# A hybrid S5 / short-convolution diffusion step on 8 cores: nine x tiles updated in place, finer tracking of loads, prologue reordered

## The edit

- Seven x tiles (13, 14, 15, 0, 1, 2, 3) still go through `xst`, now four buffers, and `xpark`. The nine tiles 4 to 12 are loaded straight to their place in `xT` as soon as the part of `XS` there has been read (`home_fetch`), updated there, and neither stored nor read back. The GLU stage reads back only tiles 13 to 15, the output projection tiles 0 to 3.
- The two DMAs of a `ushB` or `ushC` load, of a strip table and of a `p_in` load write keys of their own, so that the second no longer waits for the first.
- In the prologue, inputs of four groups are loaded at the start, behind them all of x; the buffers of `p_in` are four and those of `sqP` two. The powers are built in three wide steps, `scond` comes after the sines, and the modulation of the first two vectors is taken from PSUM at the end.
- Eight `ada_tile` calls move from the u stage of layer 0 to its output projection. The first weights of mixer 1 and of both FFNs go to extra buffers `wex`. A scan step is booked at 1.2 instead of 1.07, so fewer of them fall among the convolution tiles and more among the half tiles.

```diff
...
-    xst = [Buf(P, "xst%d" % i, offH + 30720 + i * 6144, [128, NT], F32, 3) for i in range(3)]
+    xst = [Buf(P, "xst%d" % i, (offH + 30720 + i * 6144) if i < 3 else offM, [128, NT], F32, 3) for i in range(4)]
...
+    wex = [Buf(P, "wex%d" % i, offM + o, [128, 2048], BF16) for i, o in enumerate((12288, 34816, 16384, 20480))]
+    wst = wst + [b.t for b in wex]
+
+    def wload_extra(src, i):
+        wex[i].open()
+        P.dma("pool", wex[i][:], src, writes=wex[i].k())
+        return NWS + i
+
+    def wkey(s):
+        return ("ws", s) if s < NWS else wex[s - NWS].k()[0]
...
-    act(lambda e: e.activation(out=scond[:], in_=condT[:], func=AF.Silu), condT.k(), ["scond"])
...
         if i == 15:
+            if ada_pos[0] <= 32:
+                ada_late.append((l, v, b))
+            else:
+                ada_evac(l, v, b)
+
+    ada_late = []
+
+    def ada_evac(l, v, b):
             tt_op("dve", modT[:, l, v * 16:(v + 1) * 16, :], bank(b)[:, 0:32].rearrange("p (m g) -> p m g", g=2),
...
+    act(lambda e: e.activation(out=mag1[:], in_=lrdt[:], func=AF.Exp), kk("lrdt"), kk("mag1"))
     tt_op("dve", th[:], lamim[:], dtt[:], ALU.mult, lamim.k() + kk("dtt"), kk("th"))
 
...
-    for k in range(2, 9):
-        tt_op("dve", ta[:], K(crk, k - 1), K(crk, 1), ALU.mult, kk("crk"), kk("ta"))
-        tt_op("dve", tb[:], K(cik, k - 1), K(cik, 1), ALU.mult, kk("cik"), kk("tb"))
...
+    def KK(tabv, lo, n):
+        return tabv[:, lo * 128:(lo + n) * 128]
+
+    for lo, n in ((2, 1), (3, 2), (5, 4)):
+        br = K(crk, lo - 1).unsqueeze(1).to_broadcast([128, n, 128])
+        bi = K(cik, lo - 1).unsqueeze(1).to_broadcast([128, n, 128])
+        f3 = lambda v: v.rearrange("p (k x) -> p k x", k=n)
+        ra, rb, sc1, sc2 = f3(KK(crk, 1, n)), f3(KK(cik, 1, n)), f3(wide1[:, 0:n * 128]), f3(wide2[:, 0:n * 128])
+        tt_op("dve", sc1, ra, br, ALU.mult, kk("crk"), wide1.k())
+        tt_op("dve", sc2, rb, bi, ALU.mult, kk("cik"), wide2.k())
+        tt_op("dve", f3(KK(crk, lo, n)), sc1, sc2, ALU.subtract, wide1.k() + wide2.k() + kk("crk"), kk("crk"))
+        tt_op("dve", sc1, ra, bi, ALU.mult, kk("crk", "cik"), wide1.k())
+        tt_op("dve", sc2, rb, br, ALU.mult, kk("crk", "cik"), wide2.k())
+        tt_op("dve", f3(KK(cik, lo, n)), sc1, sc2, ALU.add, wide1.k() + wide2.k() + kk("cik"), kk("cik"))
...
-            self.inp = mk("in", [128, nu, 4, 64])
+            self.inp = [alloc("%s_in%d" % (tag, i), [128, nu, 4, 64], F32, nu) for i in range(2 * nb if nb > 1 else 1)]
...
     def prep_load(pp, l, gi):
-        b = pp.inp[gi % pp.nb]
+        b = pp.inp[gi % len(pp.inp)]
         for i in range(pp.nu):
-            P.dma("sp", b[:, i].rearrange("p a c -> p (a c)"), BC_d[l, gi * pp.nu + i], reads=b.k() if i else [], writes=b.k())
+            P.dma("sp", b[:, i].rearrange("p a c -> p (a c)"), BC_d[l, gi * pp.nu + i], writes=b.k(i))
...
     def ush_load(dst, mu):
-        P.dma("sp", dst[:, SMP], us_d[mu].rearrange("t (h g) c -> h t (g c)", g=8), reads=[("us", mu)], writes=dst.k())
-        P.dma("sp", dst[:, PRM], up_d[mu].rearrange("t (h g) c -> h t (g c)", g=8), reads=[("up", mu)] + dst.k(), writes=dst.k())
+        P.dma("sp", dst[:, SMP], us_d[mu].rearrange("t (h g) c -> h t (g c)", g=8), reads=[("us", mu)], writes=dst.k(0, 1))
+        P.dma("sp", dst[:, PRM], up_d[mu].rearrange("t (h g) c -> h t (g c)", g=8), reads=[("up", mu)], writes=dst.k(2))
...
             sd = strip_d[l, mu, hf]
             P.dma("pool", wst[st][:, hf * 512:hf * 512 + 512], bass.AP(sd.tensor, sd.offset + 7 * 64, [[960, 16], [-64, 8], [1, 512]]),
-                  reads=[("strip", l, mu, hf)] + ([("ws", st)] if hf else []), writes=[("ws", st)])
+                  reads=[("strip", l, mu, hf)], writes=[("wsb", st)] if hf else [("ws", st)])
...
-        P.add("pe", mm, reads=[("ws", sc), ("ws", st)] + us.k() + Xbf.k(), writes=uk(u))
+        P.add("pe", mm, reads=[("ws", sc), ("ws", st), ("wsb", st)] + us.k() + Xbf.k(), writes=uk(u))
...
     def mixer(l):
         x_src = x_d if l == 0 else xpark_d
-        slots = [wload(w_in[l, i], 2048) for i in range(4)]
+        slots = [wload_extra(w_in[l, i], i) if l else wload(w_in[l, i], 2048) for i in range(4)]
         for b in ub:
             b.open()
...
             u_store(mu)
-            if l == 0:
-                ada_tile()
-                ada_tile()
             bm = mu - 4
             b_phase(l, bm)
             ush_load(ushB[bm % 2], bm + 2)
...
-                st_["owe"] -= 2.2 if st_["done"] < 32 else 1.07
+                st_["owe"] -= 2.2 if st_["done"] < 32 else 1.2
...
 
-        def x_fetch(n):
-            if n < NKC:
-                P.dma("sp", xst[n % 3][:], x_src[n], reads=[("xpark", n)] if l else [], writes=xst[n % 3].k())
-
-        def x_put(n):
-            if n >= 0:
-                P.dma("sp", xpark_d[n], xst[n % 3][:], reads=xst[n % 3].k(), writes=[("xpark", n)])
-
-        def half_tile(n):
-            s = wload(w_out[l, n][:, 1024:2048], 1024)
+        away = (13, 14, 15, 0, 1, 2, 3)
+
+        def half_mm(dt_):
+            s = wload(w_out[l, dt_][:, 1024:2048], 1024)
             u = next_unit()
             mm_tile(s, 8, lambda k, tt: cvr[k][:, tsl(tt)], lambda k, tt: cvr[k].k(tt), u)
-            xs = xst[n % 3]
+            return u
+
+        def away_fetch(n):
+            if n < 7:
+                P.dma("sp", xst[n % 4][:], x_src[away[n]], reads=[("xpark", away[n])] if l else [], writes=xst[n % 4].k())
+
+        def away_put(n):
+            P.dma("sp", xpark_d[away[n]], xst[n % 4][:], reads=xst[n % 4].k(), writes=[("xpark", away[n])])
+
+        def away_tile(n):
+            u = half_mm(away[n])
+            xs = xst[n % 4]
             for g, sl, tts in ((1, SMP, (0, 1)), (0, PRM, (2,))):
                 dve(lambda e, g=g, sl=sl: e.scalar_tensor_tensor(
-                    out=xs[:, sl], in0=unit(u)[:, sl], scalar=modT[:, l, 32 + n, g:g + 1], in1=xs[:, sl],
+                    out=xs[:, sl], in0=unit(u)[:, sl], scalar=modT[:, l, 32 + away[n], g:g + 1], in1=xs[:, sl],
                     op0=ALU.mult, op1=ALU.add), uk(u, *tts) + xs.k(*tts) + [("modT", l, 2)], xs.k(*tts))
-            x_put(n - 1)
-            x_fetch(n + 2)
-        x_fetch(0)
-        x_fetch(1)
-        hn = 0
+            if n:
+                away_put(n - 1)
+                away_fetch(n + 3)
+        home = [4]
+
+        def home_fetch(end, most):
+            while home[0] < min(13, most) and (home[0] + 1) * NT * 4 <= end:
+                kc = home[0]
+                xT.open(kc * 3, kc * 3 + 1, kc * 3 + 2)
+                P.dma("sp", xT[:, kc, :], x_src[kc], reads=[("xpark", kc)] if l else [], writes=xk(kc))
+                home[0] += 1
+
+        def home_tile(kc):
+            u = half_mm(kc)
+            x_update(l, 2, kc, u, (0, 1))
+            x_update(l, 2, kc, u, (2,))
+        for n in range(4):
+            away_fetch(n)
         for hn in range(7):
-            half_tile(hn)
+            away_tile(hn)
             if hn < 4:
                 ush_load(ushC[hn], hn)
             steps(3.6)
         for _ in scan:
             pass
+        away_put(6)
         c_state(l, 0)
         c_state(l, 1)
         for mu in range(8):
             c_out(l, mu)
             if mu + 2 < 8:
                 c_state(l, mu + 2)
-            half_tile(7 + mu)
+            home_fetch((min(mu + 2, 7) + 1) * (XB // 8), mu + 7)
+            home_tile(4 + mu)
             if mu + 4 < 8:
                 ush_load(ushC[mu % 4], mu + 4)
             if mu >= 2:
                 ymix_load(mu - 2)
         ymix_load(6)
-        half_tile(15)
+        home_tile(12)
         ymix_load(7)
-        x_put(15)
         P.dma("sp", nst_d.rearrange("p (s l x) -> p s l x", s=2, l=2)[:, :, l, :], nst_sb[:].rearrange("p s g r -> p s (g r)"),
               reads=[("nst", m) for m in range(8)], is_output=True)
-        xt_next = [4]
-
-        def x_loads(n):
-            for _ in range(n):
-                if xt_next[0] < NKC:
-                    kc = xt_next[0]
-                    xT.open(kc * 3, kc * 3 + 1, kc * 3 + 2)
-                    P.dma("sp", xT[:, kc, :], xpark_d[kc], reads=[("xpark", kc)], writes=xk(kc))
-                    xt_next[0] += 1
         gcs.open()
         zc.open()
         glu.open()
...
             tt_op("dve", glu[:, m, :], t[:], ymix[m][:], ALU.mult, t.k() + ymix[m].k(), glu.k(m))
-            x_loads(2 if m % 2 else 1)
+            if m in (2, 4, 6):
+                kc = 12 + m // 2
+                xT.open(kc * 3, kc * 3 + 1, kc * 3 + 2)
+                P.dma("sp", xT[:, kc, :], xpark_d[kc], reads=[("xpark", kc)], writes=xk(kc))
             if l == 0:
                 ada_tile(96)
-        x_loads(12)
         xT.open(*range(12))
         for kc in range(4):
             P.dma("sp", xT[:, kc, :], xpark_d[kc], reads=[("xpark", kc)], writes=xk(kc))
@@ -1080,6 +1120,8 @@
...
         for n, dt_ in enumerate(list(range(4, NKC)) + list(range(4))):
```

(75 more changed lines are left out.)

## The computation

```python
def layer(x, cond, l, s0, on_grid):                 # two layers, D_MODEL 2048
    sh1, sc1, g1, sh2, sc2, g2 = modulation(cond, w_ada[l], b_ada[l])   # silu(cond) @ w_ada
    h = rms_norm(x, g_mix[l]) * (1.0 + sc1) + sh1
    z = h @ w_in[l]                                 # -> u, gb, gc, v (1024 columns each)
    # u: bidirectional S5 scan, 64 groups of 16 channels, 64 complex states each
    y = gelu(Re(C @ scan(a_bar, b_bar * u)) + d_skip * u)
    y_ssm = y * sigmoid(y @ w_glu)
    y_conv = gb * conv3(gc * v)
    x = x + g1 * (concat([y_ssm, y_conv]) @ w_out)
    h = rms_norm(x, g_ffn[l]) * (1.0 + sc2) + sh2
    return x + g2 * ((silu(h @ w_gate[l]) * (h @ w_up[l])) @ w_down[l])   # D_FF 5632
```

## Where the time went without the edit

| | before |
|---|---|
| time, median of 3 runs | 5079.27 us (5064.24 to 5117.91) |
| the profiled execution | 5067.1 us |
| its span on the slowest core (core 5) | 5065.1 us |
| TensorE matmul busy | 4383.4 us (87%) |
| VectorE busy | 1992.4 us (39%) |
| ScalarE busy | 765.0 us (15%) |
| GpSimd busy | 644.7 us (13%) |
| the chain that ended last | TensorE 73%, DMA 12%, VectorE 7%, issue 4%, SyncE's queue 2% |

### One profiled run, no edit

One profiled execution on the slowest core, in us unless ns is written; L12 is line 12 of the kernel. 1 busy time (PEld: TensorE's weight loads), 2 busy tenths in 40 slices (PEclk: granted clock), 3 DMA queues, 4 the chain that ended last, 5 costly groups with the idle time before them and its releaser, 6 DMA issues.

```text
span 5065.1 us, 64835 instructions; the slowest of 8 cores (5014.8 to 5065.1 us)
## 1 busy us (share of the span) xinstructions
PE 4383.4 (87%) x24136; PEld 2081.2 (41%) x24136; DVE 1992.4 (39%) x4054; ACT 765.0 (15%) x871; POOL 644.7 (13%) x908
## 2 busy tenths in 40 slices
PE   4666896577999999999998699767799999999996
PEld 3433443333444444444443244333344444444442
DVE  6552587225344333444232449832512212020205
ACT  2242101214000110000001420031400000000002
POOL 0001111122111011111113100012200000000004
PEclk9998998788999999999999899878899999999998
DMA  6626677782554445555545442477223233232324
GB/s 151 160 42 140 121 138 178 203 183 44 88 90 83 81 83 92 93 86 91 84 80 121 104 100 51 123 188 194 45 40 61 40 60 50 43 57 42 59 42 125
DMA packets 252339, 488.53 MB, mean 96 GB/s; under 512 B 99696, under 2 KB 144512, under 8 KB 252032
## 3 DMA queue, kind: packets, MB, share of 16 engines
q0 software_dynamic: 119040, 314.63, 37.2%
q1 hardware_dynamic: 132992, 169.77, 10.6%
HBM read 695.87 MB, written 82.05 MB: 154 GB/s over the span
## 4 chain that ended last, share of the span: by engine, by line
PE 73%; DMA 12%; DVE 7%; issue 4%; SPq 2%; ACT 1%; POOL 0%; DVEq 0%; POOLq 0%; ACTq 0%
PE psum_all L756 64%; PE psum_all L774 4%; DMA xpark_scratch<-xst 2%; SPq L163 2%; DMA wst<-w_in 2%; DVE sct L434 2%; DMA ushC<-us_scratch 1%; DMA wst<-w_down 1%; PE psum_all L483 1%; DVE p_tq L434 1%; DMA p_in<-BC_in 1%; DVE acc L734 1%; DMA wst<-w_gate 1%; PE psum_all L682 1%; DMA wst<-strip_scratch 1%
## 5 line engine op out<-in xcount | busy, mean ns | idle before, releaser
L756 PE MATMUL psum_all<-hT,wst 128*128 128x512 bf16 x10752 | 2384.7, 384 | 85.1 <-DMA wst<-w_in 41.2
L756 PEld LDWEIGHTS psum_all<-hT,wst 128*128 128x128 bf16 x10752 | 1054.1, 99 | 1372.0 <-issue 155.6
L756 PE MATMUL psum_all<-ff,wst 128*128 128x512 bf16 x4224 | 941.9, 384 | 50.0 <-DVE ff L434 24.8
L934 DVE SCALAR_TENSOR_TENSOR xT<-psum_all,modT,xT 128x1024 f32<-128x1024 f32 x608 | 602.8, 1015 | 577.0 <-PE psum_all L756 574.2
L434 DVE TENSOR_TENSOR ff<-stmp,psum_all 128x1536 bf16<-128x1536 f32 (+1 forms) x96 | 155.1, 1620 | 1564.7 <-PE psum_all L756 1531.1
L756 PEld LDWEIGHTS psum_all<-ff,wst 128*128 128x128 bf16 x4224 | 411.1, 99 | 554.3 <-issue 84.6
L1098 ACT ACTIVATE stmp<-psum_all 128x1536 f32<-128x1536 f32 x84 | 122.0, 1452 | 2104.3 <-PE psum_all L756 2094.4
L163 POOL DMA_DIRECT2D wst<-w_down x272 | 144.3, 531 | 1029.8 <-PE psum_all L756 756.1
L774 PE MATMUL psum_all<-hT,wst 128*128 128x512 bf16 x768 | 195.0, 420 | 82.6 <-ACT hT L743 77.7
L163 POOL DMA_DIRECT2D wst<-w_ada x192 | 101.6, 530 | 935.1 <-PE psum_all L483 791.0
L756 PE MATMUL psum_all<-cvr,wst 128*128 128x512 bf16 x768 | 183.7, 401 | 30.9 <-DVE sct L434 18.9
(11 more groups left out here) (176 smaller groups left out, 2951.8 us busy)
## 6 DMA issues: line engine op xcount, KB each, us to landing
wst<-w_ada POOLq DMA_DIRECT2D x192, 512.0 KB, 6.9
wst<-w_gate POOLq DMA_DIRECT2D x88, 512.0 KB, 5.2
wst<-w_up POOLq DMA_DIRECT2D x88, 512.0 KB, 7.0
wst<-w_in POOLq DMA_DIRECT2D x64, 512.0 KB, 6.3
xpark_scratch<-xst SPq DMA_DIRECT2D x32, 768.0 KB, 6.8
xT<-xpark_scratch SPq DMA_DIRECT2D x32, 768.0 KB, 15.1
wst<-w_down POOLq DMA_DIRECT2D x176, 128.0 KB, 3.7
wst<-w_out POOLq DMA_DIRECT2D x64, 256.0 KB, 5.3
```

Of the source, the lines that this page charges most:

```text
L756: ins = e.matmul(bank(3 * u + tt), lhsT=wst[s][:, k * 128:(k + 1) * 128], rhs=rhs(k, tt), start=(i == 0), stop=(i == nk - 1))
L934: dve(lambda e: e.scalar_tensor_tensor(out=xT[:, dt_, sl], in0=unit(u)[:, sl], scalar=modT[:, l, v * 16 + dt_, g:g + 1], in1=xT[:, dt_, sl ...
```

## On the chip

Run time went down by 3.5%.

The changed kernel took 4912.91 us (median of 4 runs, 4900.85 to 5175.66 us), against 5079.27 us before; the ratio is 0.965 with a 95% interval of 0.9563 to 0.9737. Runs in which one group of four cores ran at a lower TensorE clock than the other, such as that of 5175.66 us, are left out of all ratios, and the stages of the fourth experiment, whose two runs were both such, are taken from the other four cores. The median of the changed kernel's other three runs is 4912.78 us.

What follows compares the result with a forecast made beforehand. The prediction took TensorE's starving as the bound, in the S5 output stages through x stores in SyncE's queue. Its terms, 95 + 18 + 5 + 35 + 12 = 165 us, gave about 4915 us, range 4860 to 4975 us.

Steps and rivals of the forecast that it cites:

- five terms: Gains over the whole kernel: 95 (rounds and scan tail), 18 and 5 (GLU), 35 (prologue), 12 (mixer 1 and FFN starts).
- Rounds and scan tail: S5 output stages, both layers: 45 to 50 us gained per layer, 95 in all, with little gain in the scan's tail.
- the stores first and the strip tables next: S5 rounds: x stores in SyncE's queue pace the stage; next come strip tables, 71.0 us of TensorE waits over both layers.
- 16 to 18 us for a round before: S5 output stages: estimated time of each of the eight rounds in the kernel before.
- 12 us for a round after: S5 output stages: estimated time of each of the eight rounds once the change is made.
- a denser TensorE: S5 output stages: TensorE should regain its clock, giving an unspecified part of the 95 us.
- GLU of layer 0: Stage taken as 158 us; its weights share DMA engines with twelve x tiles, of which three remain: 18 us gained.
- of layer 1, 5 us: GLU stage of layer 1: less idle there than in layer 0, so 5 us gained.
- Prologue: Prologue: the late load of 22.57 us goes; double buffers for squares and wide power steps add some: 35 us gained.
- Start of mixer 1 and of the FFNs: The w_in load of 10.67 us at mixer 1's start comes earlier: 12 us gained with the FFN starts.
- The moved modulation tiles: Eight modulation tiles: work moved, not removed, so 0 us.
- The strongest way to a slower kernel: Late home tiles hold up VectorE's next-round copies, and x ahead of later inputs stretches the prologue; with both, 5140 us.

Runs made afterwards that it cites:

- the fourth experiment: The changed kernel with only the two loads of a ushB or ushC block chained again; its two runs took 4975.62 and 4995.86 us.

## Looking back

### Why the prediction was right, and which of its terms were not

The prediction was 4915 us, a gain of 165 us from five terms; 4912.91 us was measured. That the two agree within 2 us is luck. By the medians of the stages, the five terms gave 146 us, not 165. The stages for which nothing was forecast came out at zero together: 35 us gained in the first part of mixer 0 and in the u and convolution stages, 24 and 1 us lost in the output projections, and 10 us lost in FFN 1 to the clock. And the 166 us between the two reported times are more than the 155 us by which the median core's span fell (5040.1 to 4885.5); in later runs the kernel before took 5059.77 us instead of 5079.27.

**The main cause.** In each layer eight rounds alternate the S5 output matmuls with a half tile of the output projection, and TensorE starved there. The rounds took 140 and 137 us before and 108 and 100 us after, 69 us of the 155. Two limits of nearly the same length held them: stores of x tiles in SyncE's queue with the loads behind them, and two strip table loads in GpSimd's queue of which the second waited for the first. Only the removal of both gives the gain. With the x tiles updated in place alone, the kernel before got rounds of 128 and 123 us and took 0.9945 (0.9912 to 0.9978) of its time, about 28 us less. With everything but that, the rounds took 129 and 125 us and the kernel 4959.43 us; with everything but the separate strip loads, 131 and 125 us and 4950.56 us; with all, 4912.91 us. So 12 and 14 us for the first alone, 11 and 12 for all the rest without it, but 32 and 37 together. A third limit lies close behind: with only the two loads of each u block (`ushB`, `ushC`) chained again, the rounds took 113 and 109 us.

**Rounds and scan tail, forecast 95 us.** The mechanism was right, the size too large: 32 + 37 us in the rounds and 2 + 5 in the tails (the seven half tiles that run among the last steps of the scan) make 76. The prediction put the stores first and the strip tables next. On the slowest core of the kernel before the chain ran so in layer 0, but in layer 1 its first four rounds already ran through the strip loads. Its 16 to 18 us for a round before fit (140 and 137 us over eight are 17.5 and 17.1), but its 12 us for a round after were not reached: 108 and 100 us are 13.5 and 12.5. It also left out a part of what the change does: chaining the u loads again takes back 5 and 9 us of the rounds and 6 of each tail, about 25 of the 76 us, and the prediction has no word on them. The part hoped from a denser TensorE is there: for the same matmuls of tail and rounds TensorE was busy 119.7 and 117.4 us before and 111.2 and 111.3 us after (medians of the cores), 15 of the 76 us, at a clock of 0.76 in both layers before and of 0.80 and 0.83 after (the slowest cores).

How the loads of a round lined up is seen where only the strip loads were chained again: one of 2.76 us, then 0.48 us of issue, then one of 4.99 us. The Trainium skill ("DMA: Bandwidth & Descriptors", section "Anatomy of one DMA — SWDGE (gpsimd) path") says that a wait for a semaphore is made by the issuing engine before dispatch; the trace agrees, as the second load is issued only when the first has landed. The same section of the Trainium skill says that most of a DMA's fixed 2 us is the receipt of its last write. No run here shows how a load's time divides.

**GLU of layer 0, forecast 18 us; of layer 1, 5 us.** Measured 18 (69 to 51) and 0. The prediction took a window of 158 us for the GLU stage that holds the output projection too, yet the saving that it named is the right one: with the nine tiles parked and read back again, the GLU of layer 0 took 69 us, and with the x tiles updated in place alone, 52. Part of it is clock: the same 320 matmuls kept TensorE busy 52.76 us at 0.89 before and 46.02 us at 0.97 after. In layer 1 TensorE was busy 43 of 47 us before, so the stage had nearly nothing to lose.

**Prologue, forecast 35 us.** Measured 38 (327 to 289), but half of the cause was missed. The prediction named the late inputs (a load of 22.57 us on the chain), double buffers and the wide power steps. Loading the inputs late again costs 15 us. Taking the modulation out of PSUM as soon as its sixteenth tile is issued costs 21 us, and the prediction didn't speak of it: VectorE takes its work in order and stood at these two operations until TensorE had finished the tiles. The waits of VectorE in the prologue of the kernel before:

```profile
DVE modT L434 <- PE psum_all L483: 46.6, 2, 36.3
DVE p_tq L434 <- DMA p_in<-BC_in: 23.5, 4, 8.2
```

What TensorE was doing in the longer of the two shows that it was not short of weights. The last four tiles ran 35 us after the four before them, though the loads of their weights had been issued at 240.21 us. In between TensorE worked on a group and on the sums of squares of x, where it waited about 3 us at a time for ScalarE:

```profile
239.06 1.89 PE L483 MATMUL psum_all<-scond,wst 128*128 128x2 bf16 x64
240.21 2.18 POOL L163 DMA_DIRECT2D wst<-w_ada  x4 [32.44 <-PE psum_all L483]
273.74 1.89 PE L483 MATMUL psum_all<-scond,wst 128*128 128x2 bf16 x64
275.74 0.19 DVE L434 TENSOR_TENSOR modT<-psum_all,b_adaT_sb 128x32 f32<-128x32 f32 x1 [36.27 <-PE psum_all L483]
```

**Start of mixer 1 and of the FFNs, forecast 12 us.** FFN 0 with the start of mixer 1 got 14 us shorter, and the two w_in loads on the chain of before, 7.79 and 10.67 us, are gone from it. That the extra weight buffers did it was not tried by itself.

**The moved modulation tiles, forecast 0.** Here the prediction erred: moved work wasn't free where it arrived. The output projection of layer 0 grew by 24 us and that of layer 1, without these tiles, by 1. The u and convolution stages shrank by 20 us in layer 0 and 7 in layer 1, and 4 or 5 of the 20 are the separate u loads. So 23 us were added and 9 to 13 taken away, an estimated loss of 10 to 14 us. No run isolates it; layer 1 serves as the control. What was taken away are waits for weights in the u and convolution stage of layer 0, before and after:

```profile
PE psum_all L756 <- DMA wst<-w_in: 29.1, 9, 5.2
PE psum_all L787 <- DMA wst<-w_in: 11.2, 7, 4.5
```

What was added is in part TensorE's wait for the weights of the moved tiles, here in the output projection of the changed kernel:

```profile
PE psum_all L494 <- DMA wst<-w_ada: 15.2, 7, 3.0
```

The tiles take 0.51 us each on TensorE (98.8 us for all 192). So 15.2 us of the 24 are waiting for their weights of 512 KB each, loaded through the same four slots, and 4 us are their matmuls, in a stage in which TensorE's waits were only 3.6 and 1.9 us before.

**What was not forecast.** The first part of mixer 0 gained 8 us and the u and convolution stage of layer 1 gained 7. Chaining the u loads again took back 3 of the 8 and nothing of the 7; the rest, and what the slower pace of the scan does alone, stays open. The strongest way to a slower kernel was late home tiles that hold up VectorE. It occurred, but small: VectorE waited once for a home tile in each layer, 12.1 and 10.5 us on the slowest core, and such loads stand on the chain with 7.89 and 7.08 us in layer 0 and 6.17 us in layer 1, ahead of the copies of the next round.

### What to carry to other kernels

Where a loop has two queues that each wait within a round, removing one wait shows only the next one: look at both before pricing the first, look for a third, and judge each part with the others in place. Read VectorE's waits too for a stage in which TensorE idles, since an engine that works in order and stands at one early result delays everything behind it. Put movable work where its loads find free slots, not where its compute time is small. When a total agrees with a forecast, compare it term by term before believing it.

### What the runs showed that was not expected

The same 480 FFN matmuls took 106.54 us in one execution, at a clock of 0.97, and 127.36 us in another, at 0.80: 21 us in one stretch that have nothing to do with the change. In the changed kernel's profile four of the eight cores took 1494 or 1495 us for the last FFN and the other four 1463 to 1468, so medians over cores and several kernels with the same code there (1466 or 1467 us against 1481) were needed to see it. A stage of 135 us at a clock of 0.77 on one core against 113 us at 0.98 likewise suggested a cause that an experiment then didn't find.
